# Thirteen of the first 78 experts' value rows scaled and summed by VectorE instead of TensorE, and the final norm's row fetched later

## The chip, the cores and the metric

The kernel runs on one core of one Trainium2 chip. The metric is the time of one execution on the device in microseconds (us), as the median of several runs. TensorE, VectorE, ScalarE, GpSimd and SyncE run side by side and wait for one another on semaphores; 16 DMA engines move data between memory and the on-chip buffer SBUF. The accumulators of TensorE lie in PSUM.

## What is computed

A whole two-block model over 512 tokens of width 1024. Nearly the whole change lies in the last part of the second block, the retrieval of single-neuron experts (the rest is left out here):

```python
def _peer(x, w_pq, sub_keys, expert_u, expert_v):
    q = (xf @ w_pq).reshape(n_tok, P_HEADS, 2, P_DHALF)
    s = jnp.einsum('thpd,phkd->thpk', q, sub_keys)
    top_s, top_i = lax.top_k(s, P_TOPK)
    cand_s = (top_s[:, :, 0, :, None] + top_s[:, :, 1, None, :]).reshape(n_tok, P_HEADS, P_TOPK * P_TOPK)
    ...
    best_s, pos = lax.top_k(cand_s, P_TOPK)
    ...
    gate = jax.nn.softmax(best_s.astype(jnp.float32), axis=-1).astype(x.dtype)
    ...
    def block(args):
        xt, it, gt = args
        u = expert_u[it]
        h = jax.nn.gelu(jnp.einsum('td,tkd->tk', xt, u), approximate=False)
        v = expert_v[it]
        return jnp.einsum('tk,tkd->td', gt * h, v)
```

`block` takes 128 tokens, with 8 * 16 = 128 experts for each. The result is added to x and goes through a last RMS norm with the weights `final_norm`.

## The kernel before

Tokens lie on the 128 partitions, in TT = 4 tiles of PAIRS = 128 experts each: 512 steps e, in 256 pairs. For one step, GpSimd issues an indirect DMA (`gather`, L2325) that brings each token its own expert, 1024 floats of u and 1024 of v, 8 KB on each of 128 partitions, 1.05 MB in all. VectorE multiplies u with the token's row and sums (the dot, L2259, result in `hdot`). Once for each pair ScalarE applies Gelu (L1655), multiplies with the gate (`coef`, L1661) and writes, for each expert, a diagonal matrix of the 128 coefficients (`diag`, L1665). TensorE multiplies this diagonal with v, in two halves of 512 columns (L1093 for the first tile, L1115 for the others), and accumulates all experts of a tile in two PSUM banks. Its last matmul of an expert raises `v_used`; GpSimd waits on `v_used` before it fetches into that buffer again.

The first SWITCH = 88 experts go round UV0 = 6 buffers (`uv_first`, expert e in buffer e % 6, of which number 4 lies in `con` and the others in `arena`); from 88 on there are UV = 10. In the trace a value matmul shows as two records a half, so one pair of experts is x8, and one expert x4.

While the first experts pass, TensorE has three other duties, in an order written out by hand: halves of the projection of the queries (`query_half`, L485 to L487, at the pairs in `HALF_AT`: 0, 1, 3, 4, 5, 6, 8, 10, 12, 13, 15, 17, 18, 20, 22, 24, 27, 29, 31, 33, 35, 37), the key scores (`key_scores`, L1007, at pairs 7, 21, 38, ...), and transposes of tokens. VectorE selects the next experts between its dots, in five steps for each piece of 32 experts: `best_keys_a` (pairs 0, 7, 22, 39), `best_keys_b` (1, 8, 23, 40), `best_pairs_a` (2, 10, 25, 42; L2173 to L2183), `best_pairs_b` (3, 11, 26, 43; L2194 to L2205) and `best_pairs_c` (4, 12, 28, 45; L2216 to L2221), each behind the dots of that pair. Of the query weights GpSimd makes a low part (`lower`, L2286), between its gathers.

The final norm's row (`final_norm`, 4 KB, copied to all partitions, 0.5 MB) goes into `fin_g`, which is the memory of `vnew`; ScalarE issues that DMA ahead of pair 0 (L1647), and VectorE waits for it in `scale_out`, first at pair 73.

## Time and profile before

| | us |
|---|---|
| median of 3 runs | 3116.67 |
| lowest, highest | 3114.62, 3117.40 |
| the profiled execution, its own time | 3121.77 |
| its span, first to last instruction | 3120.0 |
| time around the span | 1.77 |

The experts are fetched from 1785.7 us of the span to its end; expert 88 is the first of the ten-buffer ring, near 2041 us. Times in the rows are us from the start of the span. A row of the timeline is start, duration, engine, line, what is written and read, and in brackets how long the engine had been idle and who released it. In the chain of waits each piece is what the next one waited for. PE is TensorE, DVE is VectorE, ACT is ScalarE, POOL is GpSimd.

### The profile page before, as it was taken

The page shows a single profiled execution, that of the slowest core. Times are in us where ns is not written, and L with a number is a line of the kernel's source. Part 1 is how long each engine was busy: PE and PEld are TensorE (multiplying, and loading weights), DVE is VectorE, ACT ScalarE, POOL GpSimd, SP SyncE. Part 2 cuts the span into 40 slices and gives each one's busy share as a digit, 9 for nine tenths or more (in the row PEclk, how much of TensorE's full clock was granted, in tenths as well). Part 3 has the DMA queues.
Part 4 walks back from the last instruction along what each step waited for, and adds up shares of the span by engine and source line. Part 5 has one row for each costly group of instructions (what it writes and reads, how often), then busy time and mean ns, then how long its engine had stood idle before and what let it go on. Part 6 is the DMA issues. An engine that isn't in the chain of part 4 may idle for free.

```text
span 3120.0 us, 31082 instructions
## 1 busy us (share of the span) xinstructions
PE 2721.0 (87%) x10934; PEld 1806.3 (58%) x10934; DVE 1666.8 (53%) x3174; ACT 1154.9 (37%) x2559; POOL 1068.3 (34%) x722
## 2 busy tenths in 40 slices
PE   7999899999898999999899899987777777787877
PEld 5866678886677977879777655433333333333322
DVE  2047343312576433349733376587666666666644
ACT  3245432223576444333553333233222322223222
POOL 3300234443000003445234355454444444444432
PEclk9989899999998999999899999999999999999999
DMA  4200123332421002331122399999999999999997
GB/s 144 75 14 1 54 81 94 94 97 92 156 81 34 1 28 84 93 93 41 68 74 93 137 371 397 376 420 421 421 421 421 421 421 420 421 416 422 415 422 323
DMA packets 115847, 675.69 MB, mean 217 GB/s; under 512 B 16312, under 2 KB 17784, under 8 KB 49280
## 3 DMA queue, kind: packets, MB, share of 16 engines
q0 software_dynamic: 73728, 536.90, 41.9%
q1 hardware_dynamic: 31680, 114.83, 11.7%
q10 hardware_dynamic: 10304, 22.19, 2.0%
q8 instruction: 80, 1.31, 0.2%
q14 instruction: 55, 0.45, 0.0%
HBM read 667.52 MB, written 6.36 MB: 216 GB/s over the span
## 4 chain that ended last, share of the span: by engine, by line
PE 37%; DMA 25%; issue 20%; DVE 10%; ACT 4%; POOL 3%; ACTq 0%; PEldq 0%; DVEq 0%; POOLq 0%; PEld 0%
DMA arena<-in_experts,arena 25%; PE ps L485 8%; PE ps L486 8%; PE ps L487 8%; PE ps L1115 5%; PE ps L1093 4%; DVE arena L2259 3%; POOL ring_r L2286 2%; PE ps L660 1%; DVE arena L2073 1%; PE ps L632 1%; DVE arena L2072 1%; DVE arena L2055 1%; ACT coef L1661 1%; PE ps L658 1%
## 5 line engine op out<-in xcount | busy, mean ns | idle before, releaser
L2286 POOL TENSOR_TENSOR ring_r<-ring,w_hi 128x1024 fp32r<-128x1024 f32 x187 | 461.5, 2468 | 1241.7 <-ACT w_hi L1139 1117.7
L1115 PE MATMUL ps<-arena 128*128 128x512 f32 x1384 | 666.5, 627 | 170.1 <-ACT arena L1665 168.7
L2325 POOL DMA_INDIRECT arena<-in_experts,arena x456 | 489.3, 1073 | 608.0 <-PE ps L1115 448.0
L2259 DVE SCALAR_TENSOR_TENSOR arena<-arena,ring 128x1024 f32<-128x1024 f32 x346 | 421.2, 1225 | 314.3 <-DMA arena<-in_experts,arena 307.2
L1115 PEld LDWEIGHTS ps<-arena 128*128 128x128 f32 x1384 | 264.4, 199 | 560.7 <-issue 285.9
L485 PE MATMUL ps<-n_hi,w_hi 128*128 128x512 f32 (+1 forms) x1264 | 511.7, 405 | 34.6 <-DVE slot_r L1694 11.1
L487 PE MATMUL ps<-n_hi,ring_r 128*128 128x512 f32 (+1 forms) x1232 | 482.0, 391 | 0.0
L1139 ACT ACTIVATE w_hi<-ring 128x1024 fp32r<-128x1024 f32 x171 | 180.8, 1058 | 524.8 <-PE ps L487 518.1
L486 PE MATMUL ps<-slot_r,w_hi 128*128 128x512 f32 x896 | 356.3, 398 | 0.0
L1655 ACT ACTIVATE hgel<-hdot 128x2 f32<-128x2 f32 (+1 forms) x257 | 52.2, 203 | 819.3 <-DVE arena L2259 815.4
L485 PEld LDWEIGHTS ps<-n_hi,w_hi 128*128 128x128 f32 x1264 | 241.5, 191 | 109.9 <-issue 31.8
L487 PEld LDWEIGHTS ps<-n_hi,ring_r 128*128 128x128 f32 x1232 | 235.4, 191 | 53.0
L1093 PE MATMUL ps<-arena 128*128 128x512 f32 x440 | 206.6, 612 | 31.6 <-ACT arena L1665 30.6
L486 PEld LDWEIGHTS ps<-slot_r,w_hi 128*128 128x128 f32 x896 | 171.2, 191 | 43.7 <-issue 7.0
L2259 DVE SCALAR_TENSOR_TENSOR arena<-arena,gtmp 128x1024 f32<-128x1024 f32 x110 | 139.0, 1277 | 95.2 <-DMA arena<-in_experts,arena 94.8
L486 PE MATMUL ps<-low,w_hi 128*128 128x512 f32 (+1 forms) x496 | 188.3, 380 | 0.0
L1665 ACT ACTIVATE arena<-con,coef 128x128 f32<-128x128 f32 x512 | 173.6, 386 | 0.1
L1093 PEld LDWEIGHTS ps<-arena 128*128 128x128 f32 x440 | 83.4, 195 | 139.7 <-issue 90.4
L1661 ACT ACTIVATE coef<-arena,hgel 128x1 f32<-128x1 f32 x512 | 122.9, 287 | 11.1 <-PE ps L1093 2.6
L1115 PE MATMUL ps<-con,arena 128*128 128x512 f32 x152 | 78.8, 643 | 43.6 <-ACT arena L1665 43.2
L2325 POOL DMA_INDIRECT con<-in_experts,arena x56 | 65.9, 1176 | 119.3 <-PE ps L1115 82.7
L1326 ACT ACTIVATE w_hi<-ring 128x1024 fp32r<-128x1024 f32 x40 | 42.5, 1062 | 170.2 <-PE ps L487 170.2
(356 smaller groups left out, 4048.9 us busy)
## 6 DMA issues: line engine op xcount, KB each, us to landing
ring<-in_weights SPq DMA_DIRECT2D x211, 512.0 KB, 3.6
arena<-in_experts,arena POOLq DMA_INDIRECT x456, 16.0
arena<-decay_rows ACTq DMA_DIRECT2D x2, 2048.0 KB, 12.7
arena<-low_rest ACTq DMA_DIRECT2D x2, 2048.0 KB, 10.3
h_all<-in_xT ACTq DMA_DIRECT2D x2, 1056.0 KB, 6.5
h_rest<-h_all ACTq DMA_DIRECT2D x1, 2048.0 KB, 7.1
low_rest<-slot_r ACTq DMA_DIRECT2D x1, 2048.0 KB, 7.4
h_all<-h_rest ACTq DMA_DIRECT2D x1, 2048.0 KB, 8.5
```

The lines of the kernel that those rows point to most:

```text
L485: mm(out, x[0], y[0], start=start, stop=False)
L486: mm(out, x[0], y[1], start=False, stop=False)
L487: return mm(out, x[1], y[0], start=False, stop=stop)
L1093: last = mm(ps[:, half, :], diag[:, at, :], rows_[:, D + half * 512:D + half * 512 + 512], start=e == 0, stop=False)
L1115: last = mm(ps[:, yb + half, :], diag[:, at, :], rows_[:, D + half * 512:D + half * 512 + 512], start=e % PAIRS == 0, stop=e == TT * PAIRS ...
L1139: fn(w_hi[:, n % PAIR], raw, ACT.Copy).then_inc(hi_ready, 1)
L1655: fn(hgel[:, g:g + n], hdot[:, g:g + n], ACT.Gelu).then_inc(s["gelu"], 1)
L1661: fn(coef[:, g + j:g + j + 1], gates[:, t, col:col + 1], ACT.Copy, scale=hgel[:, g + j:g + j + 1]).then_inc(s["coef"], 1)
L1665: fn(diag[:, g + j, :], ident, ACT.Copy, scale=coef[:, g + j:g + j + 1]).then_inc(s["diag"], 1)
L2259: last = v.scalar_tensor_tensor(rows_[:, 0:D], rows_[:, 0:D], 1.0, h2tok[t], ALU.mult, ALU.mult, accum_out=hdot[:, at:at + 1])
L2286: g_.tensor_tensor(low, raw, w_hi[:, n % PAIR].bitcast(F32), ALU.subtract).then_inc(w_ready, 1)
L2325: g_.indirect_dma_start(rows, None, experts, bass.IndirectOffsetOnAxis(ap=idxu[:, t, col:col + 1], axis=0)).then_inc(landed, 16)
```

## The change

`ADDED` holds the experts 5, 11, 17, ..., 77, thirteen in all, all of them in buffer 5. For these ScalarE writes no diagonal and TensorE does no matmul. VectorE multiplies v with the coefficient and adds it to a running sum `added_y` (in `vnew`; the first writes it), right after the dot of the next expert, and raises `v_added`; for that it waits for the coefficient. GpSimd waits on `v_added` instead of `v_used` before it fetches into buffer 5 again. After pair 46 TensorE takes the sum into the accumulation with two matmuls against the identity and raises `added_used`. ScalarE issues the DMA of the final norm's row at pair 52, behind a wait on `added_used`, since both lie in `vnew`.

```diff
--- before.py
+++ after.py
@@ -307,7 +307,7 @@
             "uw_ready", "uw_taken", "ks_ready", "vnew_ready", "kv_ready", "os_ready", "o_taken", "state_ready",
             "lev_diff", "lev_exp", "lev_k", "lev_q", "lev_mm", "lev_taken", "lev_block", "hb_dve", "hb_act",
             "sc_mm", "sc_taken", "idx_ready", "gate_in", "gate_exp", "tok_mm", "tok_out",
-            "dots", "gelu", "coef", "gates_set", "diag", "v_used", "y_ready", "y_act", "y_out", "stored")}
+            "dots", "gelu", "coef", "gates_set", "diag", "v_used", "v_added", "added_used", "y_ready", "y_act", "y_out", "stored")}
         uv_in = [sem(f"uv_in{i}") for i in range(UV)]
         uv_first = [sem(f"uv_first{i}") for i in range(6)]
 
@@ -409,6 +409,17 @@
 
             n = e - SWITCH
             return (e % UV0, first_rows[e % UV0]) if e < SWITCH else (n % UV, rows_of[n % UV])
+
+        ADDED = [e for e in range(SWITCH - UV0) if e % UV0 == UV0 - 1]
+        added_y = vnew[:, :, :].rearrange("p a b -> p (a b)")
+
+        def by_tensor(e):
+
+            return e + 1 - sum(a <= e for a in ADDED)
+
+        def used(e):
+
+            return (s["v_added"], ADDED.index(e) + 1) if e in ADDED else (s["v_used"], by_tensor(e))
 
         def early_half(columns, m):
 
@@ -1087,12 +1098,19 @@
                 if pair in TOKENS_AT:
                     by_tokens(TOKENS_AT[pair], 4)
                 for e in (2 * pair, 2 * pair + 1):
+                    if e in ADDED:
+                        continue
                     at, rows_ = buffer(e)
-                    pe.wait_ge(s["diag"], e + 1)
+                    pe.wait_ge(s["diag"], by_tensor(e))
                     for half in range(2):
                         last = mm(ps[:, half, :], diag[:, at, :], rows_[:, D + half * 512:D + half * 512 + 512],
                                   start=e == 0, stop=False)
                     last.then_inc(s["v_used"], 1)
+                if pair == SWITCH // 2 + 2:
+                    pe.wait_ge(s["v_added"], len(ADDED))
+                    for half in range(2):
+                        last = mm(ps[:, half, :], ident, added_y[:, half * 512:half * 512 + 512], start=False, stop=False)
+                    last.then_inc(s["added_used"], 1)
             residual_end(0)
 
             for n in range(PARTS, NPARTS):
@@ -1110,7 +1128,7 @@
                             mm(ps[:, yb + half, 3 * P:4 * P], h_all[:, 4 * half + 3, META + t * P:META + (t + 1) * P],
                                ident, start=False, stop=False)
                     at, rows_ = buffer(e)
-                    pe.wait_ge(s["diag"], e + 1)
+                    pe.wait_ge(s["diag"], by_tensor(e))
                     for half in range(2):
                         last = mm(ps[:, yb + half, :], diag[:, at, :], rows_[:, D + half * 512:D + half * 512 + 512],
                                   start=e % PAIRS == 0, stop=e == TT * PAIRS - 1)
@@ -1644,9 +1662,11 @@
                 else:
                     tile()
                     take_queries(n)
-            act.dma_start(fin_g, final_norm.partition_broadcast(P)).then_inc(consts_in, 16)
             for pair in range(TT * PAIRS // 2):
                 t = pair // (PAIRS // 2)
+                if pair == SWITCH // 2 + 8:
+                    act.wait_ge(s["added_used"], 1)
+                    act.dma_start(fin_g, final_norm.partition_broadcast(P)).then_inc(consts_in, 16)
                 first = 2 * pair
                 act.wait_ge(s["gates_set"], 1 if first < TOPK else 2 if first < PART else first // PART + 2)
                 for i, n in ((0, 1), (1, 1)) if pair == LAST_PAIR else ((0, 2),):
@@ -1654,13 +1674,15 @@
                     act.wait_ge(s["dots"], pair + 1 + i)
                     fn(hgel[:, g:g + n], hdot[:, g:g + n], ACT.Gelu).then_inc(s["gelu"], 1)
                     if first == SWITCH:
-                        act.wait_ge(s["v_used"], SWITCH)
+                        act.wait_ge(*used(SWITCH - 1))
                     act.wait_ge(s["gelu"], pair + 1 + i)
                     for j in range(n):
                         col = (first + i + j) % PAIRS
                         fn(coef[:, g + j:g + j + 1], gates[:, t, col:col + 1], ACT.Copy,
                            scale=hgel[:, g + j:g + j + 1]).then_inc(s["coef"], 1)
                     for j in range(n):
+                        if first + i + j in ADDED:
+                            continue
                         act.wait_ge(s["coef"], first + i + j + 1)
                         fn(diag[:, g + j, :], ident, ACT.Copy, scale=coef[:, g + j:g + j + 1]).then_inc(s["diag"], 1)
                 if pair in HALF_AT and HALF_AT[pair] % 2:
@@ -2237,6 +2259,18 @@
                         v.scalar_tensor_tensor(outb[:, cols], ps[:, 2 * (t % 2) + half, :], small[:, 42:43], fin_g[:, cols],
                                                ALU.mult, ALU.mult).then_inc(s["y_out"], 1)
 
+            def add_values(e):
+
+                at, rows_ = buffer(e)
+                values, scale = rows_[:, D:2 * D], coef[:, at:at + 1]
+                dve.wait_ge(s["coef"], e + 1)
+                if e == ADDED[0]:
+                    last = v.tensor_scalar(added_y, values, scale, None, ALU.mult)
+                else:
+                    dve.wait_ge(s["v_added"], ADDED.index(e))
+                    last = v.scalar_tensor_tensor(added_y, values, scale, added_y, ALU.mult, ALU.add)
+                last.then_inc(s["v_added"], 1)
+
             best_keys_a(0)
             best_keys_b(0)
             best_pairs_a(0)
@@ -2258,6 +2292,8 @@
                             dve.wait_ge(uv_in[at], 16 * ((e - SWITCH) // UV + 1))
                         last = v.scalar_tensor_tensor(rows_[:, 0:D], rows_[:, 0:D], 1.0, h2tok[t], ALU.mult, ALU.mult,
                                                       accum_out=hdot[:, at:at + 1])
+                        if e % 2 == 0 and e - 1 in ADDED:
+                            add_values(e - 1)
                     last.then_inc(s["dots"], 1)
                 if pair in KEYS_A:
                     best_keys_a(KEYS_A[pair])
@@ -2328,7 +2364,7 @@
             for pair in range(SWITCH // 2):
                 for e in (2 * pair, 2 * pair + 1):
                     if e >= UV0:
-                        pool.wait_ge(s["v_used"], e - UV0 + 1)
+                        pool.wait_ge(*used(e - UV0))
                     gather(e, first_rows[e % UV0], uv_first[e % UV0])
                 n = queries_at + (4 + pair if pair < EARLY + PAIR - 4 else LOWER_AT.get(pair, 16))
                 if n < CHUNKS:
@@ -2338,9 +2374,9 @@
             for e in range(SWITCH, TT * PAIRS):
                 n = e - SWITCH
                 if 4 <= n < UV:
-                    pool.wait_ge(s["v_used"], SWITCH - ROWS + min(n, 7) + 1)
+                    pool.wait_ge(s["v_used"], by_tensor(SWITCH - 1 if n >= 8 else SWITCH - ROWS + n))
                 if n >= UV:
-                    pool.wait_ge(s["v_used"], e - UV + 1)
+                    pool.wait_ge(*used(e - UV))
                 gather(e, rows_of[n % UV], uv_in[n % UV])
```

VectorE, pairs 26 and 27: `con` is the buffer of expert 52, uv_first5 the landing of 53, uv_first0 to uv_first1 those of 54 and 55; before:

```order
L2199 TENSOR_TENSOR arena<-arena,con 128x512 [waits dve_link]
L2199 TENSOR_TENSOR arena<-arena,con 128x512
L2205 TENSOR_TENSOR arena<-arena 128x256 [waits dve_link]
L2205 TENSOR_TENSOR arena<-arena 128x256 x3
L2259 SCALAR_TENSOR_TENSOR arena,hdot<-arena,gtmp 128x1024 [waits uv_first0,dve_link]
L2259 SCALAR_TENSOR_TENSOR arena,hdot<-arena,gtmp 128x1024 [waits uv_first1]
L2259 SCALAR_TENSOR_TENSOR arena,hdot<-arena,gtmp 128x1024 [waits uv_first2]
L2259 SCALAR_TENSOR_TENSOR arena,hdot<-arena,gtmp 128x1024 [waits uv_first3]
```

and with the change:

```order
L2221 TENSOR_TENSOR arena<-arena,con 128x512 [waits dve_link]
L2221 TENSOR_TENSOR arena<-arena,con 128x512
L2227 TENSOR_TENSOR arena<-arena 128x256 [waits dve_link]
L2227 TENSOR_TENSOR arena<-arena 128x256 x3
L2293 SCALAR_TENSOR_TENSOR arena,hdot<-arena,gtmp 128x1024 [waits uv_first0,dve_link]
L2271 SCALAR_TENSOR_TENSOR vnew<-arena,coef,vnew 128x1024 [waits v_added,coef]
L2293 SCALAR_TENSOR_TENSOR arena,hdot<-arena,gtmp 128x1024 [waits uv_first1]
L2293 SCALAR_TENSOR_TENSOR arena,hdot<-arena,gtmp 128x1024 [waits uv_first2]
L2293 SCALAR_TENSOR_TENSOR arena,hdot<-arena,gtmp 128x1024 [waits uv_first3]
```

A pass over the values of expert 53, with waits on its coefficient and on the pass before it, now stands between the dots of 54 and 55.

TensorE, pair 26 and the start of the query half ahead of pair 27 (`con` is expert 52's buffer); before:

```order
L1093 MATMUL ps<-con,arena 128x512 [waits diag]
L1093 MATMUL ps<-con,arena 128x512
L1093 MATMUL ps<-arena 128x512 [waits diag]
L1093 MATMUL ps<-arena 128x512
L485 MATMUL ps<-n_hi,w_hi 128x512 [waits evac,w_ready]
L486 MATMUL ps<-slot3_r,w_hi 128x512
L487 MATMUL ps<-n_hi,ring_r 128x512
```

and with the change:

```order
L1106 MATMUL ps<-con,arena 128x512 [waits diag]
L1106 MATMUL ps<-con,arena 128x512
L496 MATMUL ps<-n_hi,w_hi 128x512 [waits evac,w_ready]
L497 MATMUL ps<-slot3_r,w_hi 128x512
L498 MATMUL ps<-n_hi,ring_r 128x512
```

The two matmuls of expert 53 with their wait on its diagonal are gone; the query half follows expert 52.

GpSimd, the gathers from expert 48 on (`con` is 52, then 58), each waiting for its buffer to come free; before, up to expert 63:

```order
L2325 DMA arena<-in_experts,arena 128x2048 [waits v_used] x4
L2325 DMA con<-in_experts,arena 128x2048 [waits v_used]
L2325 DMA arena<-in_experts,arena 128x2048 [waits v_used] x3
L2286 TENSOR_TENSOR ring_r<-ring,w_hi 128x1024 [waits hi_ready]
L2325 DMA arena<-in_experts,arena 128x2048 [waits v_used] x2
L2325 DMA con<-in_experts,arena 128x2048 [waits v_used]
L2325 DMA arena<-in_experts,arena 128x2048 [waits v_used] x5
```

and with the change, up to expert 59:

```order
L2361 DMA arena<-in_experts,arena 128x2048 [waits v_used] x4
L2361 DMA con<-in_experts,arena 128x2048 [waits v_used]
L2361 DMA arena<-in_experts,arena 128x2048 [waits v_added]
L2361 DMA arena<-in_experts,arena 128x2048 [waits v_used] x2
L2322 TENSOR_TENSOR ring_r<-ring,w_hi 128x1024 [waits hi_ready]
L2361 DMA arena<-in_experts,arena 128x2048 [waits v_used] x2
L2361 DMA con<-in_experts,arena 128x2048 [waits v_used]
L2361 DMA arena<-in_experts,arena 128x2048 [waits v_added]
```

The gather behind each one into `con` waits for VectorE's pass now, in the same place of the queue.

## Rows read from the trace of the kernel before

**Rows 1.** the page: its span and the busy times of the engines.
```profile
span 3120.0 us, 31082 instructions
...
PE 2721.0 (87%) x10934; PEld 1806.3 (58%) x10934; DVE 1666.8 (53%) x3174; ACT 1154.9 (37%) x2559; POOL 1068.3 (34%) x722
```

**Rows 2.** the table of stretches: busy us of each engine (instructions), granted clock, DMA share, GB/s.
```profile
1797.00:1820.00 23.00, 19.97 (x62) 11.17 (x61) 20.72 (x51) 11.72 (x28) 14.32 (x10) 1.00 1.00 395
1820.00:1857.00 37.00, 35.27 (x110) 19.81 (x109) 23.53 (x70) 10.92 (x37) 18.78 (x15) 1.00 0.95 341
1857.00:1900.00 43.00, 40.51 (x130) 23.25 (x129) 29.62 (x61) 15.46 (x46) 22.32 (x18) 1.00 0.98 392
1900.00:1940.00 40.00, 38.36 (x118) 21.21 (x117) 23.06 (x64) 13.29 (x41) 20.39 (x16) 1.00 1.01 411
1940.00:1980.00 40.00, 33.91 (x91) 17.36 (x90) 27.06 (x62) 13.43 (x41) 22.91 (x16) 0.96 0.92 346
1980.00:2012.00 32.00, 29.38 (x83) 15.17 (x82) 13.86 (x25) 8.10 (x31) 13.26 (x12) 1.00 0.99 396
2012.00:2060.00 48.00, 39.44 (x113) 18.72 (x112) 37.44 (x107) 17.57 (x55) 22.86 (x21) 0.93 1.01 413
2060.00:3100.00 1040.00, 810.67 (x1798) 332.44 (x1797) 682.77 (x1645) 310.67 (x1088) 439.06 (x412) 0.96 1.01 420
```

**Rows 3.** the chain that ends last, 1797 to 2012 us: start, us, what.
```profile
by line: PE ps L1093 33.0%; DMA arena<-in_experts,arena 30.9%; DVE arena L2259 6.7%; PE ps L486 3.9%; PE ps L485 3.9%; PE ps L487 3.9%; issue 2.1%; DVE arena L2205 1.8%; POOL con L2325 1.7%; ACT coef L1661 1.6%; POOL arena L2325 1.3%; POOL 
...
1831.76 3.43 PE ps L1093 x8
...
1837.99 3.43 PE ps L1093 x8
1841.42 0.91 PE ps L1007 x8
```

**Rows 4.** instructions in order of time, pairs 2 and 3: start, us, engine, line.
```profile
1808.64 1.23 DVE L2259 SCALAR_TENSOR_TENSOR arena<-arena,gtmp 128x1024 f32<-128x1024 f32 x1 [1.02 <-DMA arena<-in_experts,arena]
...
1811.92 2.36 POOL L2286 TENSOR_TENSOR query_w_r<-arena,w_hi 128x1024 fp32r<-128x1024 f32 x1
...
1812.12 2.21 DVE L2183 TENSOR_TENSOR arena<-arena 128x16 f32<-128x16 f32 x1
```

**Rows 5.** the same view, VectorE's dot of expert 25.
```profile
1870.40 1.22 DVE L2259 SCALAR_TENSOR_TENSOR arena<-arena,gtmp 128x1024 f32<-128x1024 f32 x1
```

**Rows 6.** the same view, pair 15: dot of expert 31, diagonals, values.
```profile
1885.54 1.84 DVE L2259 SCALAR_TENSOR_TENSOR arena<-arena,gtmp 128x1024 f32<-128x1024 f32 x1 [2.92 <-DMA arena<-in_experts,arena]
...
1888.11 0.68 ACT L1665 ACTIVATE arena<-con,coef 128x128 f32<-128x128 f32 x2
...
1888.78 3.59 PE L1093 MATMUL ps<-arena 128*128 128x512 f32 x8
```

**Rows 7.** the same view, pairs 26 and 27: values on TensorE, dots on VectorE.
```profile
1950.94 3.68 PE L1093 MATMUL ps<-con,arena 128*128 128x512 f32 x4 [4.36 <-ACT arena L1665]
1951.74 1.23 DVE L2259 SCALAR_TENSOR_TENSOR arena<-arena,gtmp 128x1024 f32<-128x1024 f32 x1
...
1952.90 1.22 DVE L2259 SCALAR_TENSOR_TENSOR arena<-arena,gtmp 128x1024 f32<-128x1024 f32 x1
...
1954.45 1.88 PE L1093 MATMUL ps<-arena 128*128 128x512 f32 x4
...
1958.97 7.03 PE L1093 MATMUL ps<-arena 128*128 128x512 f32 x16
```

**Rows 8.** gathers: the whole run (ns, min/median/max), then 1797 to 2012 us by line.
```profile
L2325 POOL DMA_INDIRECT arena<-in_experts,arena x456: 932/937/1991, 1785.7 to 3090.1; - x152
```

**Rows 9.** groups by line, 1797 to 2012 us: busy, mean ns, idle before, releaser.
```profile
L2325 POOL DMA_INDIRECT arena<-in_experts,arena x63 | 69.8, 1108 | 72.7 <-PE ps L1093 67.5 <-issue 4.9
```

**Rows 10.** the final norm's row: its issue, 1780 to 1830 us.
```profile
L1647 ACTq DMA_DIRECT2D vnew<-in_final_norm x1: 339/339/339, 1796.6 to 1796.6; - x1
```

**Rows 11.** DMA queues, 1797 to 1820 us: packets, MB, share of 16 engines.
```profile
q10 hardware_dynamic: 144, 0.52, 7.4%
```

## The prediction

> **What bounds the kernel now.** I read the page, then the table of stretches, the chain, and last the order of time at the places where the chain changes its engine. The page [rows 1] gives the span, 3120.0 us, and shows no engine full. The table of stretches [rows 2] says more: from 2060 us to 3100 us the DMA engines are full at 420 GB/s, so that stretch lasts as long as its bytes do, whoever multiplies them. A microsecond is won only where DMA runs below that rate while experts are fetched, and that is the part that the change touches. The shortfall of each stretch is its length times (1 - rate/420): 1.4 us (1797 to 1820), 7.0 (to 1857), 2.9 (to 1900), 0.9 (to 1940), 7.0 (to 1980), 1.8 (to 2012), 0.8 (to 2060). That is 21.8 us in all, and **the ceiling of any gain here**.
>
> Who holds DMA back? In the same rows TensorE is busy 35.3 of 37 us and 40.5 of 43, and the chain from 1797 to 2012 us [rows 3] lies 33.0% on the value matmuls (L1093) and some 12% on the query projections (L485 to L487), but 30.9% on landings. Three things take turns: TensorE, VectorE's selection of the next experts, and a ring of six buffers. The value matmuls of a pair of experts (x8) take 3.43 us, so one expert takes 1.71 us; the distance between two pairs with half a query block between them is 1837.99 - 1831.76 = 6.23 us [rows 3], of which 2.80 is the query half. DMA brings a pair (2.1 MB) in 4.99 us at 420 GB/s. So TensorE is the slower one where each pair has a query half (6.23 against 4.99), and not where none has (3.43).
>
> **The change part by part.**
>
> TensorE loses 13 experts (5, 11, ..., 77): 13 x 1.71 = 22.3 us, and gets one sum back after pair 46, one expert's price, 1.71 us, under a full DMA. ScalarE loses 13 diagonals, 0.34 us each (two are 0.68 [rows 6]), on no path. VectorE gains 13 passes over 128x1024. Before has no such pass, but the dot has the same form (two SBUF operands and a product), 1.22 to 1.23 us [rows 5, 7]. So 13 x 1.23 = 16.0 us; the first, with one operand, lies between 0 and 1.23, and I take 1.23.
>
> Where DMA is full, landings are 2.5 us apart (1.05 MB at 420 GB/s) and a dot is 1.23, so a pass fits in the gap of about 1.25 before the odd dot. The buffer of the added expert then comes free after the next dot and the pass, about 5 us after its own dot began; by TensorE it is 1.23 + 1.1 (ScalarE) + 3.4 = 5.7 us. So nothing is lost there. GpSimd waits on that pass in its queue order, with the four later gathers already under way. The places where chain and engines are tight decide, one stretch at a time (minus is earlier):
>
> 1797 to 1857: pass 5 stands between the dots of pair 3, right behind the selection step, and nothing covers it: +1.23. Against it, the final norm's row no longer travels here: 0.52 MB [rows 11], issued at 1796.6 [rows 10], 1.25 us of a full DMA; the dot of expert 5 waited 1.02 us for its landing [rows 4]. I take these two as cancelling. If VectorE's L2183 now gets in ahead of GpSimd's subtraction (it took 2.21 us, starting 0.20 behind it [rows 4]), up to 2.0 more is won; that end is kept for the range. Pairs 3 to 6 then queue on TensorE, and expert 11 gives -1.71, up to the scores (L1007, 1841.42 [rows 3]), for which VectorE waits. Pass 17 stands in the next packed selection stretch: +1.23. Net -0.5.
>
> 1857 to 1900: pass 23 delays the dot of expert 25 (1870.40 [rows 5]), again behind selection with no gap: +1.23. Expert 29 gives -1.71 on TensorE at pair 14, but pair 15 can't use it: the dot of 31 starts on its landing at 1885.54 and ends at 1887.38, its diagonals start at 1888.11 and its values at 1888.78 [rows 6]. The values start as soon as they may. What expert 29 gives is idle time. I take 0 (from -1.2 to +1.2).
>
> 1900 to 1940: DMA is nearly full (411), and 0.9 us is all that can come; I take -0.7 for expert 41.
>
> 1940 to 1980: TensorE, after a wait of 4.36 us, runs expert 52 in 3.5 us (1950.94 to 1954.45), then 53, then a query half, then pairs 27 and 28 from 1958.97 [rows 7]. Without 53: 1954.45 + 2.80 = 1957.25, -1.7. Pass 53 stands between the dots at 1951.74 and 1952.90 [rows 7]: the odd dot ends near 1955.35, its diagonals near 1956.9, just in time. Expert 59 gives up to 1.7 more, but the landings behind it take most of that. I take -2.0.
>
> 1980 to 2012: few query halves, DMA at 396: -0.3 for buffers that come free earlier, out of 1.8. After 2012: passes 71 and 77 in gaps.
>
> Sum: -0.5 + 0 - 0.7 - 2.0 - 0.3 = **-3.5 us**. The final norm's row is now fetched at pair 52, under full DMA: 0.52 MB at 420 GB/s = **+1.25**; nobody waits for it until pair 73. The sum taken from SBUF at pair 46 and the wait ahead of ScalarE's DMA are long met: 0 (up to 1.71 if DMA ran dry there, which 420 GB/s excludes). In all -2.25 us. The profiled execution took 3121.77 us, 1.77 around its span; it becomes 3119.5, which stands 5.1 above the median of 3116.67 as before. Against the median: **3114.4 us**.
>
> One row speaks against more passes on VectorE. A gather's issue takes 932 ns at least and 1991 at most [rows 8], with a mean of 1108 between 1797 and 2012 us [rows 9]; and L2183 waited behind GpSimd's L2286 [rows 4]. At the mean's excess, 0.18 us, thirteen passes cost nothing to speak of; at the maximum's excess, 1.06 us each on the path, 13.8. I take 0 and keep 3 us for the range. The Trainium skill (SBUF — State Buffer, "Who interferes with whom") says that a VectorE instruction with two SBUF inputs and a GpSimd instruction that reads SBUF take a shared port pair by exclusive lock, the later one blocked to the end. The stall of L2183 agrees. By that rule alone twelve passes could each hold one gather for their length, 14.8 us at worst; by the mean of the rows it is 2.
>
> **The rivals.**
>
> *TensorE's queue is the whole story.* All five added experts that stand inside TensorE's pieces of the chain (11, 17, 29, 41, 53) count: 5 x 1.71 = 8.6; the passes hide; with the late row +1.25. 3116.67 - 8.6 + 1.25 = **3109.3 us**. For it: 33% of the chain and 95% busy. Against it: pair 15 starts on a landing, and the ring of six. Beyond it lies the ceiling, 3116.67 - 21.8 + 1.25 = 3096.1.
>
> *VectorE takes TensorE's place: slower.* Six passes (5, 17, 23, 47, 53, 77) stand in or beside selection steps, where VectorE has no gap: 20.7 busy of 23 us in the first stretch and 37.4 of 48 in the last before full speed [rows 2]. If each shifts its odd dot and so pair, gather and landing, and TensorE's relief is idle time as at pair 15, it is 6 x 1.23 = 7.4, + 1.25 = 8.6: **3125.3 us**. It decides from the point where the gap ahead of the odd dot is under 1.23 us and TensorE has no queue. Against it: at three of the six places TensorE has a queue.
>
> *The move does nothing.* Landings set all, TensorE's freed time is idle, and only the row's 1.25 us stays: **3117.9 us**. Then the change shortens TensorE and no path.
>
> **How the numbers follow.** Forecast (-0.5 to -5.5 us) 0.50; nothing or a little slower (up to +3) 0.14; TensorE's queue 0.25, of which 0.07 is below 3106; VectorE 0.11. A measurement of this kernel tells 0.2%, 6.2 us, from no change: faster is below 3110.4. Of the queue rival nearly all is below it (0.24), and 0.02 of the forecast's end: 0.26. Slower than 3122.9: most of VectorE's case, 0.10. The rest, 0.64, is no change. The range takes the forecast, the idle case and most of both rivals: 3106 to 3121, leaving 0.07 below and 0.11 above.
>
> **What would show it.** TensorE's busy time falls by about 20.6 us (12 experts net), VectorE's rises by 16, the chain from 1797 to 2012 us loses L1093 share, and DMA there is still below 420. Pair 15's values start within 1 us of their diagonals. The stretch 1940 to 1980 shows more than 346 GB/s, while 1857 to 1900 stays near 392. Wrong if the time between the first gather and full DMA shrinks by more than 6 us (the queue rival), or if odd dots of pairs 3, 9, 12 and 27 push TensorE's values out by their 1.23 us (VectorE). Passes longer than 1.3 us, or gathers with a mean above 1.2 us, would mean that the two engines hold each other up. What I am least sure of is the first stretch, where one avoided stall is worth 2 us.

## The result: slower by a quarter of a per cent

The changed kernel takes 3125.68 us (median of 11 runs, 3120.71 to 3131.39) against 3116.67 us (median of 11, 3114.62 to 3124.35) for the kernel before. The ratio is 1.0026 [1.0017, 1.0036]: slower, where the prediction had 3114.4 us, with a range from 3106 to 3121. The profiled execution of the changed kernel took 3125.68 us. All medians and means of times in this document are of fast executions; one of the eleven of the kernel with 27 experts left out took 9180.6 us and isn't counted.

The page gives its span and the busy times, to be held against [rows 1]:

```profile
span 3123.9 us, 30998 instructions
...
PE 2703.6 (87%) x10886; PEld 1793.8 (57%) x10886; DVE 1685.3 (54%) x3187; ACT 1150.8 (37%) x2546; POOL 1071.1 (34%) x722
```

TensorE lost 48 matmul records (12 experts, four each), yet only 17.4 us of busy time, where 12 experts less at 1.71 us are 20.6. VectorE gained 18.5 us for 13 passes. So somewhere the same matmuls took longer.

The table of stretches, in the changed kernel. Columns are as in [rows 2]: stretch, length, busy us of PE, PEld, DVE, ACT and POOL (instructions), granted clock of TensorE, DMA share, GB/s. The first gather is issued 9.25 us earlier in this execution (1776.45 us against 1785.70), so the stretches of [rows 2] are moved by 9.25 us.

```profile
1787.75:1810.75 23.00, 17.65 (x57) 10.50 (x56) 21.77 (x50) 11.44 (x27) 14.07 (x10) 0.96 0.98 362
1810.75:1847.75 37.00, 32.36 (x97) 18.30 (x96) 24.52 (x69) 9.88 (x32) 20.89 (x14) 0.92 0.89 327
1847.75:1890.75 43.00, 38.97 (x111) 21.60 (x111) 30.18 (x63) 14.05 (x40) 22.25 (x16) 0.89 0.94 351
1890.75:1930.75 40.00, 34.55 (x102) 18.57 (x101) 25.40 (x51) 9.99 (x32) 22.06 (x16) 0.96 0.97 381
1930.75:1970.75 40.00, 32.47 (x80) 16.77 (x80) 31.31 (x80) 13.88 (x39) 18.82 (x15) 0.87 0.94 358
1970.75:2002.75 32.00, 26.77 (x68) 13.97 (x69) 18.25 (x26) 7.50 (x29) 16.95 (x13) 0.89 0.98 377
2002.75:2050.75 48.00, 39.53 (x112) 19.57 (x111) 36.29 (x99) 16.57 (x50) 21.07 (x20) 0.90 0.98 392
2050.75:3100.00 1049.25, 814.01 (x1820) 334.89 (x1818) 686.95 (x1656) 313.85 (x1101) 440.57 (x418) 0.96 1.01 420
```

Two columns have changed together. DMA moves less than before in six of the seven stretches ahead of full speed (362 against 395, 327 against 341, 351 against 392, 381 against 411, 377 against 396, 392 against 413), and the granted clock, which was 1.00 in five of the seven, is 1.00 in none. The last line is as before: 420 GB/s. The loss lies where experts are fetched below full rate, the place that the prediction looked at, with the other sign.

**One figure for this place.** In what follows "the stage" is the time from the issue of the first gather to the issue of the 89th indirect one. It holds the same 88 fetches in every kernel here, and it leaves out when the execution reaches the first one. That matters: the code ahead of the first gather is the same in all of them, and yet it ends anywhere between 1774 and 1787 us, so that total times scatter by some microseconds. The stage in the execution of before, then in that of the changed kernel, same columns:

```profile
1785.70:2032.15 246.45, 226.48 (x700) 126.05 (x699) 156.00 (x380) 82.79 (x250) 130.80 (x101) 0.99 0.97 380
```

```profile
1776.45:2035.18 258.73, 222.41 (x652) 123.70 (x651) 176.18 (x394) 80.15 (x238) 139.50 (x100) 0.92 0.95 362
```

The stage is 12.3 us longer in this pair of executions, and from there on both kernels take about the same time. TensorE is busy 222.41 us with 652 matmul records against 226.48 with 700: 341 ns each against 324.

**Where the time sits in the order of instructions.** The changed kernel, TensorE and VectorE around one added expert (17): start, us, engine, line, operation, and in brackets the idle time before it with what ended it. L2293 is the dot, L2271 the pass, L1106 the value matmuls of this stage, L1687 the diagonals.

```profile
1842.64 1.22 DVE L2293 SCALAR_TENSOR_TENSOR arena<-arena,gtmp 128x1024 f32<-128x1024 f32 x1
...
1843.79 1.28 DVE L2271 SCALAR_TENSOR_TENSOR vnew<-arena,coef,vnew 128x1024 f32<-128x1024 f32 x1
1844.99 1.22 DVE L2293 SCALAR_TENSOR_TENSOR arena<-arena,gtmp 128x1024 f32<-128x1024 f32 x1
...
1847.37 2.93 PE L1106 MATMUL ps<-arena 128*128 128x512 f32 x3 [4.25 <-ACT arena L1687]
```

And two stretches of the table, cut at that last line (columns as above):

```profile
1843.00:1847.40 4.40, 0.15 (x2) 0.03 (x1) 4.36 (x7) 1.06 (x5) 2.96 (x2) 0.92 1.02 398
1847.40:1854.00 6.60, 6.60 (x9) 2.72 (x10) 5.60 (x21) 1.48 (x6) 0.93 (x1) 0.54 0.89 307
```

TensorE has nothing to do for 4.25 us, since expert 17 isn't its own any more and the next diagonals aren't there. When they come, its granted clock is at the half level (0.54 of full speed in the mean of this stretch; the two levels are 1.2 and 2.4 GHz), three matmul records take 2.93 us, nine fill 6.6 us, and DMA falls from 398 to 307 GB/s, as the buffers come free late. The pass between the two dots is there too: it puts the odd dot off by its 1.2 us. So there are two candidates at the same place, and the trace alone doesn't part them.

**Such waits stand at the same places each time.** Each of the two kernels was profiled three times. In the stage of before, TensorE waits for 2.5 us or more just once in each execution, ahead of expert 52 (pair 26), 165 to 168 us behind the first gather. In the change it does so five, seven and six times: ahead of the values of pair 3 (33 to 34 us behind the first gather), pair 9 (69 to 71, shown above), pair 19 (130 to 132), pair 26 again (170 to 174) and pair 30 (193 to 197), and in some executions ahead of pair 23 (155) and pair 34 (216 to 220). Pairs 3, 9 and 30 are those right behind the added experts 5, 17 and 59. In the first two of the three executions the clock falls at all the places of the shared list, in the third at all but pair 19.

### The profile page after: what moved, and what is told of

It is laid out like the page before. It is cut to its first block, busy times and chain, and to the rows that moved or that the text cites. A ratio compares the mean times of both kernels' runs of the same rounds, so it can differ in the third digit from the quotient of the medians.

```text
span 3123.9 us, 30998 instructions
## 1 busy us (share of the span) xinstructions
PE 2703.6 (87%) x10886; PEld 1793.8 (57%) x10886; DVE 1685.3 (54%) x3187; ACT 1150.8 (37%) x2546; POOL 1071.1 (34%) x722
## 4 chain that ended last, share of the span: by engine, by line
PE 36%; DMA 25%; issue 20%; DVE 11%; ACT 4%; POOL 3%; ACTq 0%; PEldq 0%; DVEq 0%; POOLq 0%; PEld 0%
DMA arena<-in_experts,arena 25%; PE ps L496 8%; PE ps L497 8%; PE ps L498 8%; PE ps L1133 5%; DVE arena L2293 3%; PE ps L1106 3%; POOL ring_r L2322 2%; PE ps L671 1%; DVE arena L2095 1%; PE ps L643 1%; DVE arena L2094 1%; DVE arena L2077 1%; ACT coef L1681 1%; DVE h_all L2107 1%
## 5 line engine op out<-in xcount | busy, mean ns | idle before, releaser
L1133 PE MATMUL ps<-arena 128*128 128x512 f32 x1384 | 658.5, 621 | 173.3 <-ACT arena L1687 173.2
L2293 DVE SCALAR_TENSOR_TENSOR arena<-arena,ring 128x1024 f32<-128x1024 f32 x346 | 421.0, 1225 | 311.0 <-DMA arena<-in_experts,arena 310.2
L1133 PEld LDWEIGHTS ps<-arena 128*128 128x128 f32 x1384 | 262.2, 197 | 559.6 <-ACT arena L1687 279.6
L1106 PE MATMUL ps<-arena 128*128 128x512 f32 x388 | 196.8, 655 | 48.0 <-ACT arena L1687 48.0
L2293 DVE SCALAR_TENSOR_TENSOR arena<-arena,gtmp 128x1024 f32<-128x1024 f32 x110 | 143.6, 1315 | 86.0 <-DMA arena<-in_experts,arena 85.2
L1687 ACT ACTIVATE arena<-con,coef 128x128 f32<-128x128 f32 x499 | 169.8, 386 | 0.1
L1106 PEld LDWEIGHTS ps<-arena 128*128 128x128 f32 x388 | 78.2, 209 | 152.2 <-issue 83.8
## 6 DMA issues: line engine op xcount, KB each, us to landing
arena<-decay_rows ACTq DMA_DIRECT2D x2, 2048.0 KB, 12.3
```

The costliest lines, as they stand in the source:

```text
L1106: last = mm(ps[:, half, :], diag[:, at, :], rows_[:, D + half * 512:D + half * 512 + 512], start=e == 0, stop=False)
L1133: last = mm(ps[:, yb + half, :], diag[:, at, :], rows_[:, D + half * 512:D + half * 512 + 512], start=e % PAIRS == 0, stop=e == TT * PAIRS ...
L1687: fn(diag[:, g + j, :], ident, ACT.Copy, scale=coef[:, g + j:g + j + 1]).then_inc(s["diag"], 1)
L2293: last = v.scalar_tensor_tensor(rows_[:, 0:D], rows_[:, 0:D], 1.0, h2tok[t], ALU.mult, ALU.mult, accum_out=hdot[:, at:at + 1])
```

## The experiments: parts of the change one at a time

The theories, once this was seen: **clock** (taking values off TensorE makes idle times, after which it works at half speed), **passes** (VectorE has no gap for them), **row** (the final norm's row, 1.25 us), and the prediction's relief of TensorE with its gain. "us at half clock" below is the time that the trace's records of the granted clock show at the lower level inside the stage. The stage and the half clock are of profiled executions, one where no number is given. The last two columns compare the timed runs (10 to 12 of each kernel, 5 for "each pass twice") with 11 to 35 of before on the same chip: difference of the means, which is uncertain by 2 to 4 us, and the ratio with its 95% interval.

| kernel | stage, us | us at half clock | time, us | ratio |
|---|---|---|---|---|
| before (three executions) | 246.5, 250.4, 251.2 | 3.4, 10.2, 10.2 | | |
| the change (three) | 258.7, 258.0, 252.3 | 41.0, 37.5, 23.9 | +7.7 | 1.0026 [1.0017, 1.0036] |
| row late | 248.8 | 10.2 | +1.6 | 1.0007 [0.9996, 1.0017] |
| 13 experts left out (two) | 255.6, 252.7 | 34.1, 30.7 | +3.0 | 1.0009 [0.9998, 1.0019] |
| the same, filler on TensorE (two) | 246.3, 248.1 | 3.4, 10.2 | -0.4 | 1.0001 [0.9991, 1.0012] |
| the same, half the filler | 250.9 | 20.5 | +1.2 | 1.0001 [0.9988, 1.0014] |
| 27 experts left out | 240.6 | 30.7 | -4.0 | 0.9989 [0.998, 0.9998] |
| passes beside TensorE's work | 254.3 | 17.1 | +4.5 | 1.0014 [1.0003, 1.0026] |
| each pass twice | 261.8 | 17.1 | +12.0 | 1.0042 [1.0029, 1.0055] |
| the change with filler | 249.3 | 10.2 | +4.3 | 1.0016 [1.0007, 1.0025] |
| the change, pass behind both dots | 254.1 | 23.9 | +4.7 | 1.0017 [1.0008, 1.0025] |
| with filler, pass behind | 253.7 | 13.7 | +3.2 | 1.0009 [1.0, 1.0018] |
| 7 added experts, in gaps | 248.1 | 10.2 | +1.4 | 1.0009 [1.0, 1.0018] |
| 6 added experts, beside selection | 247.5 | 10.2 | +3.6 | 1.0013 [1.0003, 1.0023] |

### The row alone

The kernel before with one line moved:

```
-            act.dma_start(fin_g, final_norm.partition_broadcast(P)).then_inc(consts_in, 16)
             for pair in range(TT * PAIRS // 2):
                 t = pair // (PAIRS // 2)
+                if pair == SWITCH // 2 + 8:
+                    act.dma_start(fin_g, final_norm.partition_broadcast(P)).then_inc(consts_in, 16)
```

> The kernel before with the final norm's row fetched at pair 52 and nothing else. Both theories: +0 to +1.3 us, so 3116.5 to 3118; over +3 would make the row a cause of its own.

Measured: +1.6 us in the time, with an interval from -1 to +5 us; from the first gather to the end 1338.4 us against a mean of 1337.5 in three executions of before. The expectation is met. The row's 1.25 us fits, but isn't told from nothing by this run.

### Relief alone: the 13 experts left out

The change without its passes and its sum: nobody multiplies the values of the 13 experts, and their buffers come free with their dots.

```
         def used(e):
-            return (s["v_added"], ADDED.index(e) + 1) if e in ADDED else (s["v_used"], by_tensor(e))
+            return (s["dots"], e // 2 + 1) if e in ADDED else (s["v_used"], by_tensor(e))
...
-                        if e % 2 == 0 and e - 1 in ADDED:
-                            add_values(e - 1)
```

> The thirteen added experts are left out altogether: no value matmul on TensorE, no pass on VectorE, no sum; buffer 5 comes free with the dots; the final norm's row is fetched late. Their share of the result is missing. Clock theory (TensorE, with less to do between its waits, falls to half clock, and its values then take twice as long): no faster than before in spite of 22 us less work, 3114 to 3124 us, and over 20 us at half clock between the first gather and gather 88. VectorE theory (the thirteen passes shift the odd dots): without passes it is faster than before, 3106 to 3112 us.

Measured: +3.0 us (3119.78 us in the median), and a stage of 255.6 us: what the clock theory expected. This is the run that turned the question round. It does less work than before on TensorE, less on ScalarE, nothing more on VectorE, frees 13 buffers sooner, and still isn't faster. Without a single pass it spends 34.1 us at half clock, near the change's 41.0, and much of the change's longer stage is there. TensorE in it, at the place shown above:

```profile
1838.63 1.98 PE L1106 MATMUL ps<-con,arena 128*128 128x512 f32 x4 [0.39 <-ACT arena L1681]
1843.66 6.64 PE L1106 MATMUL ps<-arena 128*128 128x512 f32 x8 [3.06 <-ACT arena L1681]
```

Its eight matmul records take 6.64 us, where a pair takes 3.43 us on before's chain [rows 3]. Its stretches around that point:

```profile
1836.00:1843.00 7.00, 4.22 (x14) 2.17 (x12) 6.44 (x22) 1.34 (x6) 2.83 (x3) 0.98 1.00 407
1843.00:1850.00 7.00, 6.33 (x9) 2.72 (x9) 5.62 (x17) 2.17 (x9) 1.35 (x2) 0.53 0.97 369
```

### The same with filler: only the clock put back

The kernel just shown, and in the place of each left-out expert up to 71 two matmul calls, which are four records in the trace (48 in all), whose result nobody reads:

```
                     if e in ADDED:
+                        if e == ADDED[0]:
+                            pe.wait_ge(s["sc_taken"], 2)
+                        if e < 76:
+                            for half in range(2):
+                                mm(ps[:, 5, :], ident, h_all[:, half, META:META + 512], start=True, stop=True)
                         continue
```

> As e1_drop (thirteen experts left out, no passes), and TensorE runs two matmuls of the values' shape into an unread bank in place of each of the first twelve. Their share of the result is missing. Clock theory: more work on TensorE makes the stage shorter: 246 to 250 us from the first gather to gather 88, against 255.6 in e1_drop, at most 14 us at half clock, and 3116 to 3119 us. If the work itself counted, the stage would be as long as e1_drop's or longer, over 255, and the time 3120 or more.

Measured: the stage is 246.3 us with 3.4 us at half clock. The filler costs TensorE 22.6 us of its time, by the group of its lines:

```profile
L1106 PE MATMUL ps<-h_all,con 128*128 128x512 f32 x48 | 22.6, 593 | 0.0
```

and the stage gets 9.3 us shorter by it, DMA going from 365 to 378 GB/s:

```profile
1776.04:2031.63 255.59, 218.55 (x650) 122.11 (x649) 157.28 (x379) 80.05 (x238) 134.31 (x100) 0.93 0.95 365
```

```profile
1774.46:2020.71 246.25, 224.28 (x696) 125.58 (x695) 161.39 (x380) 79.13 (x237) 129.41 (x100) 0.99 0.97 378
```

The first line is the kernel without the filler, the second that with it. With 46 more matmul records TensorE is busy only 5.7 us longer. Of the theories here only the clock lets more work on the busiest engine shorten the stage. The pair at the same place:

```profile
1841.30 3.70 PE L1111 MATMUL ps<-arena 128*128 128x512 f32 x8 [1.34 <-ACT arena L1686]
```

It waits 1.34 us, not 3.06, and takes 3.70 us, not 6.64. The median, 3115.15 us, is just under the 3116 to 3119 that were expected.

Do the timed runs agree? This pair differs by 3.5 us against its own runs of before, with some 3.9 us of uncertainty, which alone proves nothing. But filler was put into three kernels: this one, the change, and the change with the pass behind both dots (both below). It took off 3.5, 3.4 and 1.5 us, in the mean 2.8, with an uncertainty of 2.0. And every timed run has its mean granted clock: 0.9613 with the 13 left out and 0.9635 with filler as well; 0.9585 in the change and 0.9631 with filler; 0.9602 and 0.9634 with the pass behind. Before has 0.9628 to 0.9636. So in each of the three filler brings the mean clock back to that of before.

**Half the filler** (one matmul call for each expert in the place of two, `range(1)`) asks for the dose:

> As e8_drop_filler with one matmul of 512 columns for each left-out expert instead of two, so half the filler. Their share of the result is missing. Clock theory: between e8_drop_filler and e1_drop, stage 247 to 252 us with 7 to 25 us at half clock, 3115 to 3119 us. If filler helped in another way than by the clock, the stage would not follow the time at half clock.

Measured: 250.9 us and 20.5 us at half clock. With full, half and no filler it is 3.4, 20.5 and 34.1 us at half clock, and 246.3, 250.9 and 255.6 us for the stage. Both go in the same order, as expected, and a microsecond at half clock costs (255.6 - 246.3) / (34.1 - 3.4) = 0.30 us; the second executions of the full and the empty kernel give (252.7 - 248.1) / (30.7 - 10.2) = 0.22.

### More relief: 27 experts left out

`ADDED` of the kernel without filler takes two in six (`e % UV0 in (2, 5)`); the buffers come free with the coefficient.

> As e1_drop with twice as many experts left out, two of every six of the first 82 (27), their buffers free once their coefficient is there. Their share of the result is missing. Clock theory: 44 us less work gives nothing still, 252 to 260 us for the stage with over 34 us at half clock, 3117 to 3124 us. TensorE's queue as the cause of before's shortfall: stage near its bytes at 420 GB/s, under 242 us, and 3106 to 3112 us.

Measured: 0.9989 [0.998, 0.9998], a stage of 240.6 us, with 30.7 us at half clock. That misses what the clock theory expected (252 to 260 us, over 34 at half clock) and meets the queue's stage (under 242), though not its time: the median is 3113.76 us, not 3106 to 3112. If relief of TensorE were worth nothing, this kernel would be no faster than the one with 13 left out. Its stage is 12 to 15 us shorter than theirs, at about the same us at half clock. The clock theory by itself doesn't give that. So TensorE's work and the buffers that wait for it do hold this stage, as the prediction said (here the 27 buffers are also freed as soon as the coefficient is there, and the two aren't told apart); with 13 taken off, the clock takes at least what that relief brings. What this kernel gains it gains by leaving work out.

### The passes alone

TensorE multiplies all values as before; VectorE makes its 13 passes too, and their sum isn't used.

```
         def by_tensor(e):
-            return e + 1 - sum(a <= e for a in ADDED)
+            return e + 1
...
+                        if e - UV0 in ADDED:
+                            pool.wait_ge(s["v_added"], ADDED.index(e - UV0) + 1)
```

> TensorE multiplies all experts as before, and VectorE makes its thirteen passes as well; buffer 5 waits for both; the passes' sum isn't used; the row is fetched late. Clock theory: clock near 1.00 from 1780 to 2040 us, time 3117 to 3121 us (row 1.25 and a little of the passes). VectorE theory: as slow as the change or slower, 3124 to 3130 us.

Measured: +4.5 us, a stage of 254.3 us, 5.0 more than the mean of before (249.3). With the row's share taken off (+1.6) it is 2.9 us of time for 13 passes, 0.2 us each, with 4.4 us of uncertainty. The median, 3119.80 us, is where the clock theory had it, and the stage isn't. Two more pairs of kernels differ by the passes: the change against the 13 left out (+4.7), and the same two with filler (+4.8). In the mean of the three the passes cost 4.1 us, with an uncertainty of 2.3. So they are neither all hidden nor on the path in full (16 us). The 17.1 us at half clock in this one execution are more than before's 10.2; over the timed runs the mean granted clock is as before (0.9627 against 0.9628).

**Each pass twice** has the same edit with one more pass ahead of each:

```
                 dve.wait_ge(s["coef"], e + 1)
+                link(v.tensor_tensor(added_y, values, values, ALU.mult) if e == ADDED[0] else
+                     v.scalar_tensor_tensor(added_y, values, scale, added_y, ALU.mult, ALU.add))
```

> e2_passes with each of the thirteen passes made twice, TensorE still doing all the values; the sum isn't used. VectorE theory: the passes' price over e3_row_late doubles, from 3 us to 6 to 8: 3123 to 3127 us, stage 256 to 260 with the clock above 0.9. If passes hide, 3118 to 3121.

Measured: +12.0 us and a stage of 261.8 us. Both are above what was expected (256 to 260, and a median of 3130.86 us against 3123 to 3127). At the same 17.1 us of half clock the second pass costs 7.5 us in the stage, and 7.5 in time, more than the first one's 5.0: some of the first was hidden in gaps that the second no longer finds.

### The change with filler

The change complete, with the same filler matmuls.

> The change, and TensorE runs two matmuls of the values' shape, identity times rows of h_all into a bank nobody reads, in place of each of the first twelve added experts' values (5 to 71), without waiting for a diagonal. Clock theory: the clock stays near 1.00 in the stage, stage time as before, 3115 to 3120 us. VectorE theory: nothing changes or it gets worse, 3125 to 3131 us.

Measured: a stage of 249.3 us with 10.2 us at half clock, against 258.7, 258.0 and 252.3 us in the three executions of the change. In time it is +4.3 against the change's +7.7; its median, 3120.21 us, is just above the 3115 to 3120 of the clock theory. In this one execution the stage is again what it is before the change; the timed runs are still 4.3 us slower than before, which the clock theory alone doesn't give. What is left is the passes' and the row's.

### The pass behind both dots

```
                         last = v.scalar_tensor_tensor(rows_[:, 0:D], ...
-                        if e % 2 == 0 and e - 1 in ADDED:
-                            add_values(e - 1)
                     last.then_inc(s["dots"], 1)
+                    if part[0] - 1 in ADDED:
+                        add_values(part[0] - 1)
```

> The change with each pass behind both dots of the next pair instead of between them. VectorE theory in its milder form (the pass costs by holding up the odd dot and so the pair's Gelu): 2 to 5 us faster than the change, 3120 to 3123. Clock theory alone: as the change, 3123 to 3128, over 30 us at half clock.

> e4_filler with the pass behind both dots. If the clock takes most of what the change lost and the odd dot the rest: stage 246 to 249 us, 3116 to 3119 us, level with the row fetched late alone. If it stays at 3120 or more, the passes cost by something other than the odd dot.

Measured: against its own runs of before the change with this edit is at +4.7 us and the change at +7.7, a gain of 3 us with 3.8 of uncertainty; it spends 23.9 us at half clock, less than the 30 that the clock theory alone expected, and as much as the third execution of the change. With the filler as well, time falls by 1.1 us against the change with filler, less than the runs can tell (3119.77 us in the median, just above the 3116 to 3119 expected), while the one profiled stage is 4.4 us longer (253.7, where 246 to 249 was expected). The two disagree, and what the place of the pass is worth at a kept clock stays open.

### Which experts: seven in gaps, six beside selection

The prediction's VectorE rival named six passes (5, 17, 23, 47, 53, 77). The change's list was replaced by those six, and by the other seven, of which the last six are shown first:

```
-        ADDED = [e for e in range(SWITCH - UV0) if e % UV0 == UV0 - 1]
+        ADDED = [11, 29, 35, 41, 59, 65, 71]
```

> The change for seven experts alone, those whose pass falls where VectorE waits for landings (11, 29, 35, 41, 59, 65, 71). If passes cost only beside selection steps, and the clock falls with the work taken away: half the clock's price and no pass's, 3117 to 3120 us, stage 248 to 251. If every pass costs alike, 3120 to 3123.

> The change for the other six alone, those whose pass falls in or beside a selection step (5, 17, 23, 47, 53, 77). VectorE theory: nearly all of the passes' price is here, 3121 to 3126 us, stage over 253. If every pass costs alike, 3119 to 3122 and the stage as e9_gap7's.

Measured: stages of 248.1 us (seven in gaps) and 247.5 us (six beside selection), both with 10.2 us at half clock, and +1.4 and +3.6 us in time. The six did not lengthen the stage as a whole, against what the VectorE theory expected (over 253), while their median, 3120.36 us, is in the 3119 to 3122 of "every pass costs alike", and the seven's, 3117.57, is not in its 3120 to 3123.

The stage as a whole hides what happened. Each of these figures is of one profiled execution, and that of the six is the fastest of its twelve. The trace shows more: gather 24 is issued 70.1 to 70.5 us behind the first one in before's three executions, 3.8 us later in the change (mean of three), and 4.0 us later with the six alone, with 5, 17 and 23 among them. The two waits of TensorE are there as well (3.6 us at 33, 4.3 at 70), each with its half clock. With the seven alone, of which only 11 lies there, gather 24 comes 2.3 us early. So at its first places the VectorE rival's six cost what the change costs. Further on this execution makes up for it, by 3.7 us between gathers 53 and 66 alone, and why isn't shown.

What costs there, the pass or the missing value? At gather 24 the passes alone are 0.7 us late, the 13 left out 1.8 (mean of two), both together 3.8, and both with filler 0.4. The wait ahead of pair 9 is 2.5 us with the passes alone, 3.1 with the values missing and 4.2 to 4.3 with both. The two lengthen the same wait.

### The same kernels once more

Since one execution with 3.4 or 41.0 us at half clock could be an accident, before and the change were profiled twice more, the kernel with 13 left out and that with filler once more.

> A second profiled execution of the kernel before. Clock theory: at most 14 us at half clock between the first gather and gather 88, stage 245 to 250 us. If the clock is chance: anything from 3 to 41 us.

> A second profiled execution of the change. Clock theory: over 24 us at half clock, stage 253 to 260 us. If the clock is chance: anything from 3 to 41 us.

> A second profiled execution of e1_drop (thirteen experts left out, their share missing). Clock theory: over 20 us at half clock, stage 250 to 257 us.

> A second profiled execution of e8_drop_filler (the same with filler matmuls). Clock theory: at most 14 us at half clock, stage 245 to 249 us.

> A third profiled execution of the kernel before. Clock theory: at most 14 us at half clock between the first gather and gather 88, stage 245 to 250 us.

> A third profiled execution of the change. Clock theory: over 24 us at half clock, stage 253 to 262 us.

Measured (table above): at half clock 10.2 and 10.2 us before, 37.5 and 23.9 in the change, 30.7 with 13 left out, 10.2 with filler. In these four kernels the groups don't overlap: 3.4 to 10.2 where TensorE has its matmuls or filler, 23.9 to 41.0 where it hasn't. Three expectations are missed by little: before's stages of 250.4 and 251.2 us (up to 250), and the third change's 252.3 us and 23.9 us at half clock (from 253, over 24). The stages of before (246.5 to 251.2) and of the change (252.3 to 258.7) don't overlap either, by a margin of 1.1 us; within the change, the execution with the least half clock has the shortest stage.

## Why the prediction was wrong

**The sum, in the prediction's own terms.** Its -2.25 us is made of four: the row (1.25 us won early, 1.25 lost late), relief of TensorE (1.71 + 0.7 + 2.0 + 0.3 = 4.7 us won), two passes of 1.23 us, and nothing for the clock. The timed runs give each as a difference of two kernels:

| | predicted | measured, us |
|---|---|---|
| the row fetched late | 0 | +1.6 (± 3.2) |
| 13 experts left out, TensorE kept busy | -4.7 | -2.1 (± 4.5) |
| TensorE left idle in their places | no term | +3.5 (± 3.9) |
| the passes | +2.5 | +4.7 (± 3.7) |
| sum | -2.25 | +7.7 (± 2.9) |

The figures in brackets are 95% intervals, and of the single parts only the passes' is clear of nothing. With all pairs of kernels that differ by one part, the clock is 2.8 (± 2.0) and the passes 4.1 (± 2.3), and both are clear of nothing. The profiled stages agree on the sum and not on its parts: before 249.3 in the mean; 13 experts left out and TensorE kept busy 247.2, which is -2.1; TensorE left idle 254.1, +7.0; the passes added 256.3, +2.2; in all +7.0 us. The executions of one kernel differ by up to 6.4 us there. Up to gather 53, where those of before differ by 1.7, the same three steps are -0.4, +3.9 and +4.5, in all +8.0. So of what made the kernel slower, the clock and the passes have about half each; which has more isn't settled. From the first gather to the end the means are 1337.5 us before and 1345.8 in the change, +8.3, and the medians of the times differ by 9.0.

**Where it was lost.** How much later than in before a gather is issued, counted from the first gather (means of three executions each), beside the prediction's steps:

| up to | near, in before's time | change later by | in this step | predicted |
|---|---|---|---|---|
| gather 24 | 1857 | 3.8 | +3.8 | -0.5 |
| gather 39 | 1900 | 4.3 | +0.4 | 0 |
| gather 53 | 1940 | 8.0 | +3.7 | -0.7 |
| gather 66 | 1980 | 6.6 | -1.4 | -2.0 |
| gather 79 | 2012 | 5.7 | -1.0 | -0.3 |
| gather 88 | 2032 | 7.0 | +1.3 | 0 |

Step by step:

- **The ceiling of 21.8 us, and the place.** Right. From 2060 us on DMA runs at 420 GB/s in both kernels, and all that changed did so ahead of it.
- **1797 to 1857.** Wrong: +3.8, predicted -0.5. The odd dot behind pass 17 was late as the step says, and TensorE, which the step saw as relieved, waited 4.25 us and went on at half clock (1847.37, shown above). The first pass, at least, was cheap, 0.74 us where 1.23 was taken. The stall of before's L2183 [rows 4], for whose absence 2.0 us were kept, didn't vanish either: the same instruction, L2205 now, started ahead of GpSimd's subtraction, but behind a gather of GpSimd, and took 3.00 us, to the end of the subtraction. Getting in ahead of the subtraction, on which the 2.0 us rested, didn't help.

```profile
1801.35 0.94 POOL L2361 DMA_INDIRECT arena<-in_experts,arena  x1 [0.78 <-PE ps L1106]
...
1801.75 3.00 DVE L2205 TENSOR_TENSOR arena<-arena 128x16 f32<-128x16 f32 x1
1802.31 2.39 POOL L2322 TENSOR_TENSOR query_w_r<-arena,w_hi 128x1024 fp32r<-128x1024 f32 x1
```

- **1857 to 1900.** Right, in size (+0.4) and in its mechanism. The values of pair 15 start 0.44 us behind the start of their diagonals, and TensorE idled 1.89 us before them; what expert 29 gave was idle time, as predicted:

```profile
1881.41 2.28 DVE L2293 SCALAR_TENSOR_TENSOR arena<-arena,gtmp 128x1024 f32<-128x1024 f32 x1 [1.07 <-DMA arena<-in_experts,arena]
...
1884.41 0.68 ACT L1687 ACTIVATE arena<-con,coef 128x128 f32<-128x128 f32 x2
...
1884.85 1.55 PE L1106 MATMUL ps<-arena 128*128 128x512 f32 x3 [1.89 <-ACT arena L1687]
```

  But the rate in these stretches fell from 392 to 351 GB/s, where "near 392" was forecast.

- **1900 to 1940.** Wrong: +3.7, predicted -0.7 for expert 41. TensorE waits 3.65 us for pair 19 here, 132 us behind the first gather (2.5 us in the other two executions), and in two of the three its clock falls there and again at 155 us. With the 13 left out and no pass the step is +1.7, with filler instead -0.3, with the passes alone +1.1.
- **1940 to 1980.** Right in kind and about in size (-1.4, predicted -2.0; 358 GB/s against 346), but not by what was named. Expert 52 ran in 3.78 us after a wait of 4.37 us, 53 was gone, and pairs 27 and 28 began at 1957.62, 7.3 us behind expert 52, against 8.0 in before [rows 7]. So 0.7 came of the 1.7 for expert 53:

```profile
1950.33 3.78 PE L1106 MATMUL ps<-con,arena 128*128 128x512 f32 x4 [4.37 <-ACT arena L1687]
...
1957.62 7.03 PE L1106 MATMUL ps<-arena 128*128 128x512 f32 x16
```

  Why did one expert need 3.5 us there, when the prediction gives an expert 1.71? Before's own table answers, cut at the wait and at the matmuls behind it:

```profile
1946.00:1951.00 5.00, 0.64 (x3) 0.06 (x1) 4.90 (x13) 2.60 (x7) 2.95 (x3) 1.00 1.03 365
1951.00:1955.00 4.00, 4.00 (x6) 1.70 (x7) 3.09 (x7) 0.93 (x5) 0.11 (x1) 0.57 0.89 328
```

  The granted clock was 0.57 of full speed. The kernel before showed, in the very rows that the prediction used, what a wait of 4.36 us does to the matmuls that follow it.

- **The final norm's row.** The ledger has it twice, 1.25 us won early and 1.25 lost late. The row alone measured +1.6 (± 3.2), and its gather 24 comes 0.3 us early, so neither half is shown.
- **Port contention, 0.** The pass takes 1.28 us without company, 1.42 in the mean and 2.84 at most; that is 1.6 us for the 11 passes of this form between 1790 and 2012 us, not all of it on the path. In the kernel with the passes beside TensorE's full work the mean is 1.71 us, in the change with filler 1.28, so its size isn't one number. The gathers' mean rose from 1108 to 1201 ns, which the prediction had named as a sign of the two engines holding each other up. It was a bad sign to name: with the 13 experts left out and no pass at all the mean is 1206, and in the third execution of before it is 1211.

**The steps that failed** are "expert 11 gives -1.71 on TensorE" in 1797 to 1857 (net -0.5, measured +3.8) and "-0.7 for expert 41" in 1900 to 1940 (measured +3.7). Throughout the ledger freed TensorE time was given a gain or nothing, never a loss. An idle time isn't free if the clock falls in it. The ledger had no term for the clock, though [rows 2] has a column for it, with 0.96 in the stretch with the long wait, and rows 7 have the matmuls at half speed. It should have listed each place where the change takes the last matmuls out of a wait that is already long. Measured, that term is some 3 to 7 us. The relief itself was put at 4.7 us where 2.1 were measured, and the passes at 2.5 where 4.7 were, the ledger having a price for them at three of thirteen places (5, 17 and 23, the last inside a step taken as 0).

The **VectorE rival** gave 3125.3 us, and the time came out at 3125.68, partly by luck. It had two things right: the passes cost, and two of its places, pairs 3 and 9, are where the change first falls behind. But it put 7.4 us on six odd dots, where all thirteen passes cost 2.2 to 4.7, and it took TensorE's idle time as worth nothing, where it costs. The **queue rival** had something in it, as the kernel with 27 left out shows, but only when enough is taken off. **The move does nothing** fails on the clock in the same way as the forecast.

**What stays open**: how much of the 7.7 us is the clock's and how much the passes'; why TensorE's clock falls behind some waits of 2.5 us and not behind others; how the passes' price divides between gaps and selection steps; what the place of the pass between or behind the dots is worth once the clock is kept. No kernel here that computes everything beat the kernel before.

## What to carry to other kernels

Before taking work off TensorE in a stage where it waits often, read the granted clock beside each wait: if matmuls behind a wait already run at half speed, removing the work next to such a wait can cost more than it frees, and a gain may need so much taken off that the queue, and not the clock, decides. To tell the two apart, put matmuls that nobody reads in the place of those removed; if the time falls and the granted clock rises, it was the clock. And when a profile disagrees with a sum, compare how far the same instructions have moved, counted from a common start, in several executions of each kernel: that shows the step that failed, while one stage of one execution can hide it.
